# Four-layer decoder trunk on eight cores: load and store order, the end of attention, the last tile in halves, and first projections ahead of the norm

**Profile.** The page is one execution under the profiler, slowest core; times in us unless marked ns, Lnnn a source line. Parts: engine busy times, 40 slices in busy tenths (PEclk is TensorE's granted clock), DMA queues, the critical chain, the costliest instruction groups (busy, mean ns, idle before and its releaser), DMA issues.

```text
span 3081.2 us, 45337 instructions; the slowest of 8 cores (3062.6 to 3081.2 us)
## 1 busy us (share of the span) xinstructions
PE 2956.8 (96%) x16749; PEld 1439.7 (47%) x16749; DVE 2026.0 (66%) x2222; ACT 1631.6 (53%) x2636; POOL 614.3 (20%) x507
## 2 busy tenths in 40 slices
PE   6999879999999999999999999999999987999997
PEld 3666534444444444444444444444466653444443
DVE  3455568749758888659658695685645556875963
ACT  4455575446534554446546644565456557544652
POOL 0000004304300014304300242242000000430430
PEclk9999999999999999999999999999999999999999
DMA  5211014534544654434453544445221101444463
GB/s 145 42 22 32 15 27 76 86 65 77 85 79 69 101 92 77 85 67 81 79 86 62 88 77 80 72 76 86 42 42 22 32 15 31 77 82 69 80 133 93
DMA packets 50904, 211.42 MB, mean 69 GB/s; under 512 B 5888, under 2 KB 6016, under 8 KB 49664
## 3 DMA queue, kind: packets, MB, share of 16 engines
q0 software_dynamic: 46080, 191.39, 36.6%
q1 hardware_dynamic: 3744, 15.03, 1.5%
q10 hardware_dynamic: 864, 2.10, 0.2%
HBM read 391.47 MB, written 8.39 MB: 130 GB/s over the span
## 4 chain that ended last, share of the span: by engine, by line
PE 87%; DVE 4%; ACT 4%; issue 2%; DMA 2%; DVEq 0%; ACTq 0%; SPq 0%; POOLq 0%
PE PS L641 39%; PE PS L675 20%; PE PS L736 9%; PE PS L745 6%; PE PS L836 3%; PE PS L617 2%; PE PS L784 2%; PE PS L875 2%; PE PS L767 1%; PE PS L706 1%; PE PS L601 1%; DVE TB L1430 1%; DMA X<-xT 1%; DVE TB L1491 1%; ACT SQ L1095 0%
## 5 line engine op out<-in xcount | busy, mean ns | idle before, releaser
L641 PE MATMUL PS<-XN,WB 128*128 128x512 bf16 x5632 | 1221.0, 379 | 8.5 <-DVE TB L1353 5.8
L641 PEld LDWEIGHTS PS<-XN,WB 128*128 128x128 bf16 x5632 | 551.0, 98 | 675.0 <-issue 12.7
L675 PE MATMUL PS<-BIG,WB 128*128 128x512 bf16 x2816 | 613.7, 379 | 0.0
L1353 DVE SCALAR_TENSOR_TENSOR TB<-PS,DWV,TB 128x1023 f32<-128x1023 f32 x352 | 450.6, 1280 | 197.8 <-ACT TB L1013 190.8
L1605 POOL TENSOR_TENSOR BIG<-TB 128x1024 bf16<-128x1024 f32 x176 | 435.9, 2477 | 683.1 <-ACT TB L988 617.2
L1356 DVE SCALAR_TENSOR_TENSOR TB<-PS,DWV,TB 128x1022 f32<-128x1022 f32 x352 | 451.0, 1281 | 37.5 <-DVE TB L1353 0.9
L675 PEld LDWEIGHTS PS<-BIG,WB 128*128 128x128 bf16 x2816 | 275.6, 98 | 332.2
L1013 ACT ACTIVATE TB<-PS,DWV 128x1024 f32<-128x1024 f32 (+1 forms) x352 | 390.1, 1108 | 0.1
L736 PE MATMUL PS<-XN,WB 128*128 128x512 bf16 x1536 | 369.7, 386 | 13.3 <-DVE XN L1269 4.7
L1319 DVE TENSOR_TENSOR TB<-TB 128x512 f32<-128x512 f32 x114 | 78.8, 691 | 269.9 <-ACT TB L973 269.7
L1011 ACT ACTIVATE TB<-PS,HC,DWV 128x1 f32<-128x1 f32 x352 | 104.3, 346 | 234.3 <-PE PS L641 229.3
(11 more groups left out here) (102 smaller groups left out, 2492.0 us busy)
## 6 DMA issues: line engine op xcount, KB each, us to landing
WB<-wup POOLq DMA_DIRECT2D x176, 512.0 KB, 5.2
WB<-wdn POOLq DMA_DIRECT2D x64, 704.0 KB, 6.6
WB<-wqkv POOLq DMA_DIRECT2D x24, 768.0 KB, 8.0
WB<-cwin POOLq DMA_DIRECT2D x16, 768.0 KB, 7.5
WB<-cwout POOLq DMA_DIRECT2D x16, 512.0 KB, 5.7
WB<-pwout POOLq DMA_DIRECT2D x16, 512.0 KB, 5.3
X<-xT SPq DMA_DIRECT2D x4, 1024.0 KB, 28.4
yT<-X SPq DMA_DIRECT2D x4, 1024.0 KB, 13.2
```

Of the source, the lines that this page charges most:

```text
L641: ins = e.matmul(PS[2 * s3 + tt], lhsT=WB[:, lo:lo + 128], rhs=XN[:, xo:xo + 512], start=(kc == 0), stop=(kc == 7))
L675: ins = e.matmul(PS[BK[("dn", l, t, m)]], lhsT=WB[:, lo:lo + 128], rhs=BIG[:, io:io + 512], start=(n == 0), stop=(n == 21))
L1353: e.scalar_tensor_tensor(out=TB[:, o + 1:o + 1024], in0=ps[:, 0:1023], scalar=DWV[:, dwo + 1:dwo + 2], in1=TB[:, o + 1:o + 1024], op0=ALU. ...
```

**Timings so far.**

- times, us: 3080.64, 3193.75, 3210.59 (median 3193.75)
- profiled execution, us: 3082.74
- its span, slowest core, us: 3081.2 (cores 3062.6 to 3081.2)
- granted clock by core: 0.992 to 0.996
- PE busy: 2956.8 us, 96%
- DVE busy: 2026.0 us, 66%
- ACT busy: 1631.6 us, 53%
- chain that ended last: PE 87%, DVE 4%, ACT 4%, issue 2%, DMA 2%

**Reference program.**

```python
# BATCH 8, SEQ 2048, D_MODEL 1024, DEPTH 4; layers 0 and 3 attention, 1 gated short conv, 2 pooling
def rms_norm(x, g):
    y = x * lax.rsqrt(jnp.mean(x * x, axis=-1, keepdims=True) + RMS_EPS)
    return y * g

def dilated_attention_mixer(x, w_qkv, w_o):
    # w_qkv (1024, 3 groups * 3 * 512), 8 heads of 64 a group; w_o (512, 1024)
    qkv = (x @ w_qkv).reshape(b, s, 3, 3, 8, 64)
    for g, (window, dilation) in enumerate(((128, 1), (512, 4), (2048, 16))):
        o, lse = dilated_group_attention(qkv[:, :, g, 0], qkv[:, :, g, 1], qkv[:, :, g, 2], slopes_g, window, dilation)
        ...
    wts = softmax(stack(lses), axis=0)
    return einsum("gbsh,gbshc->bshc", wts, stack(outs)).reshape(b, s, 512) @ w_o

def conv_ffn(x, w_up, w_dw, w_down):     # w_up (1024, 5632), w_down (2816, 1024)
    h = causal_depthwise_conv(x @ w_up, w_dw)
    g, u = split(h, 2)
    return (silu(g) * u) @ w_down

for i in range(4):
    x = x + rms_norm(mixer_i(rms_norm(x, g[i, 0])), g[i, 1])
    x = x + rms_norm(conv_ffn(rms_norm(x, g[i, 2])), g[i, 3])
```

**Modification.** Four things. (1) At the start: the first 512 tokens are scaled by the norm's weights alone as they arrive (`raw`), and the queries and keys of pass 0 are projected from that (`raw_proj`); the product is multiplied by the norm's factor when it leaves PSUM (`evict_raw`), while XN is written anew with the normed values for the other projections. The first three weight loads wait for other pieces of X than before, and the loads of tokens 1024 to 2047 wait for the second weight block. (2) In attention: the projections of passes 3, 4 and 10 are dealt otherwise, pass 10 now holding its own value projections. (3) At attention's end: the last den/mix of pass 11 and the squares come one to three output blocks later; the output blocks 4 to 7 of tile 3 are run each behind one tile of the up projection; and `by_vector` hands the scaling of blocks 5 to 7 of tile 1 from ScalarE to VectorE. (4) At the end: the down projections 5 to 7 of the last tile are done in two halves of 256 tokens, with a root, scaling, residual and store for each half.

```diff
...
-        return [("pj",) + x for x in u]
+        return [("pj",) + x for x in u[2 if (l, t) == (0, 0) else 0:]]
...
-        out += S0 + Q0 + [("dist",)] + A0 + S1[:4]
-        out += deal(tile(0), [(0, S1[4:]), (1, Q1), (2, A1[:1]), (3, A1[1:2]), (4, A1[2:3]), (5, A1[3:]), (6, S2[:4])])
+
+        for c in range(8):
+            out += [("raw", c), S0[c], Q0[c]]
+        out += [("pjr", c) for c in range(8)] + [Q0[8], ("dist",), ("evr",)] + A0 + S1[:4]
+        out += deal(tile(0), [(0, S1[4:]), (1, Q1), (2, A1[:1]), (3, A1[1:2]), (4, A1[2:3]), (5, A1[3:] + S2[:4])])
...
-    fill = {0: [(2, u) for u in per_pass(2)[6:]], 1: [(3, u) for u in per_pass(3)], 2: [(4, u) for u in per_pass(4)[:6]], 3: [(4, u) for u in per_pass(4)[6:]],
-            10: [(11, u) for u in per_pass(11)[:6]]}
-    for k in range(4, 10):
+    qk3, v3 = [(3, u) for u in per_pass(3)[:8]], [(3, u) for u in per_pass(3)[8:]]
+    four = [(4, u) for u in per_pass(4)]
+    fill = {0: [(2, u) for u in per_pass(2)[6:]], 1: qk3, 2: v3 + four[:4], 3: four[4:]}
+    for k in range(4, 9):
         fill[k] = [(k + 1, u) for u in per_pass(k + 1)]
+
+    fill[9] = [(10, u) for u in per_pass(10) if u[0] == "q"]
+    fill[10] = [(10, u) for u in per_pass(10) if u[0] == "v"] + [(11, u) for u in per_pass(11)[:6]]
...
+        if k == 10:
+            at = [0, 1, 2, 3, 5, 7, 9, 11, 13, 15]
...
-    out += o(1, 1) + q1(1, 0) + p(0, 0) + pv(7) + o(1, 2) + q1(1, 1) + [("den", k, 3)] + p(0, 1) + [("first",)]
-
-    out += o(1, 3) + q1(1, 2) + [("mix", k, 3)] + squares(0, 0, 1)
-    out += o(1, 4) + q1(1, 3) + sums(0, 0, 1) + p(0, 2)
-    out += o(1, 5) + q1(1, 4) + squares(0, 2, 3) + p(0, 3)
-    out += o(1, 6) + q1(1, 5) + sums(0, 2, 3)
-    out += o(1, 7) + q1(1, 6) + squares(0, 4, 5)
+    out += o(1, 1) + q1(1, 0) + pv(7) + p(0, 0) + o(1, 2) + q1(1, 1) + p(0, 1) + [("first",)]
+
+    out += o(1, 3) + q1(1, 2) + p(0, 2)
+    out += o(1, 4) + q1(1, 3) + squares(0, 0, 1) + p(0, 3)
+    out += o(1, 5) + q1(1, 4) + sums(0, 0, 1) + [("den", k, 3), ("mix", k, 3)]
+    out += o(1, 6) + q1(1, 5) + squares(0, 2, 3)
+    out += o(1, 7) + sums(0, 2, 3) + q1(1, 6) + squares(0, 4, 5)
...
-    for m in range(1, 6):
-        out += o(3, m) + q1(3, m - 1) + (a(1, m) if m < 4 else [])
+    for m in range(1, 4):
+        out += o(3, m) + q1(3, m - 1) + a(1, m)
     return out
+
+
+def by_vector(l, j, t, m):
+
+    return l % 3 == 0 and j == 1 and (t == 0 or (t, m) in ((1, 5), (1, 6), (1, 7)))
...
-                d[h].post(l, 3, 2, [(0, 14), (1, 14), (2, 15)], root=13)
-                for m in range(7):
-                    d[h].put(2 * m + 2 if m < 5 else m + 9, ("Q", l, 3, 3, m))
+                for m in range(5):
+                    d[h].put(2 * m + 2, ("Q", l, 3, 3, m))
...
+            def last_sum(c, x):
+
+                k = (3, 3, 3)
+                if c == 0:
+                    take(6 + x, "act", ("rs",) + k + (x,))
+                u = k + (c,) if c < 5 else k + (c, x)
+                w.wait_ge(*T.at("act", ("sqo",) + u))
+                o = 256 * x if c < 5 else 0
+                e.matmul(PS[6 + x][:, 0:256], lhsT=ONES[:, :], rhs=SB512[QB[u]][:, o:o + 256], start=(c == 0), stop=(c == 7)).then_inc(
...
+                if first:
+
+                    for n, (q, tt) in enumerate(((0, 0), (1, 0), (0, 1), (1, 1))):
+                        tile(q, tt)
+                        BK[("pr", l, 3, 4 + n)] = 7
+                        attn_out(l, 3, 4 + n)
+                        square_sum(l, 1, 3, 3 + n)
...
+                def half(m, x, ks):
+
+                    wn, woff = wo[m]
+                    if ks[0] == 0:
+                        take(mm_bank(("dn", 3, 3, m, x)), "act", ("sqo", 3, 3, 3, m, x))
+                    for n in ks:
+                        lo = woff + n * 128
+                        io = n * 1024 + 512 + 256 * x
+                        ins = e.matmul(PS[BK[("dn", 3, 3, m, x)]][:, 0:256], lhsT=WB[:, lo:lo + 128], rhs=BIG[:, io:io + 256], start=(n == 0), stop=(n == 21))
+                    if n == 21:
+                        ins.then_inc(*T.up("pe", ("dn", 3, 3, m, x), ("w", wn)))
                 for n, (m, tt) in enumerate(DOWN):
                     t = 2 * h + tt
+                    if l == 3 and h and n == 13:
+                        half(5, 0, range(22))
+                        side([("M", 3, 3, 2)])
+                        half(6, 0, range(22))
+                        last_sum(5, 0)
+                        half(7, 0, range(22))
+                        last_sum(6, 0)
+                        half(5, 1, range(8))
+                        last_sum(7, 0)
+                        half(5, 1, range(8, 22))
+                        half(6, 1, range(22))
+                        last_sum(5, 1)
+                        half(7, 1, range(22))
+                        last_sum(6, 1)
+                        last_sum(7, 1)
+                        return
...
+                def raw_proj(kc):
+
+                    if kc == 0:
+                        wts[0] = next_w("wqkv%d" % l, ORDER[0][1] * 4 + ORDER[0][0])
+                    wn, woff = wts[0]
+                    w.wait_ge(*T.at("dve", ("raw", kc)))
+                    for wh in range(2):
+                        b = 6 + wh
+                        BK[(l, 0, "q", wh, 0)] = b
+                        if kc == 0:
+                            take(b, "dve", ("evr", wh))
+                        lo = woff + kc * 384 + wh * 128
+                        ins = e.matmul(PS[b], lhsT=WB[:, lo:lo + 128], rhs=XN[:, kc * S:kc * S + 512], start=(kc == 0), stop=(kc == 7))
+                    ins.then_inc(*T.up("pe", ("pjr", kc), ("w", wn)))
...
+            def half_root(x):
+                k = (3, 3, 3)
+                if x == 0:
+                    i = rn[0] % 2
+                    RS[k] = rs(i)
+                    hold(("rs", i), "dve", ("post", 3, 3, 3, 3, 1))
+                r = RS[k][:, 256 * x:256 * x + 256]
+                w.wait_ge(*T.at("pe", ("st",) + k + (x,)))
+                e.activation(out=r, in_=PS[6 + x][:, 0:256], func=AF.Ln, scale=1.0 / 1024.0, bias=EPS).then_inc(*T.up("act", ("rs",) + k + (x,)))
+                w.wait_ge(*T.at("act", ("rs",) + k + (x,)))
+                e.activation(out=r, in_=r, func=AF.Exp, scale=-0.5).then_inc(*T.up("act", ("rstd",) + k + (x,)))
...
+                def raw(c):
+
+                    if c == 0:
+                        w.wait_ge(*T.at("cstg", "c"))
+                    w.wait_ge(*T.at(*arrival(c, 0)))
+                    e.tensor_scalar(out=xns(c, 0), in0=xs(c, 0), scalar1=GV[:, c:c + 1], scalar2=None, op0=ALU.mult).then_inc(*T.up("dve", ("raw", c)))
+
+                def evict_raw():
+
+                    base = set_of(0)
+                    Dl = DIL[ORDER[0][1]]
+                    nu = 512 // Dl
+                    w.wait_ge(*T.at("act", ("rstd", 0, 0, 0)))
+                    w.wait_ge(*T.at("pe", ("pjr", 7)))
+                    for wh in range(2):
+                        o = base + (KO if wh else QO)
+                        ov = BIG[:, o:o + S].rearrange("p (r u) -> p r u", r=Dl)[:, :, 0:nu]
+                        iv = PS[BK[(l, 0, "q", wh, 0)]].rearrange("p (u r) -> p r u", r=Dl)
+                        e.tensor_tensor(out=ov, in0=iv, in1=RS[(0, 0, 0)].rearrange("p (u r) -> p r u", r=Dl), op=ALU.mult).then_inc(
+                            *T.up("dve", ("evr", wh), *([("k", l, 0, 0)] if wh else [])))
...
-                def first_tile(m):
-
-                    if m == 0:
+                def scaled(t, m):
+
+                    if (t, m) == (0, 0):
                         w.wait_ge(*T.at("dve", ("msk", l, 10, 7)))
                         w.wait_ge(*T.at("act", ("mexp", l, 23)))
                     go = (l * 4 + 1) * 8
-                    w.wait_ge(*T.at("act", ("sqo", l, 1, 0, m)))
-                    e.tensor_scalar(out=hs(l, 1, 0, m), in0=PS[BK[("pr", l, 0, m)]], scalar1=GV[:, go + m:go + m + 1], scalar2=None, op0=ALU.mult).then_inc(
-                        *T.up("dve", ("hs", l, 1, 0, m)))
+                    w.wait_ge(*T.at("act", ("sqo", l, 1, t, m)))
+                    e.tensor_scalar(out=hs(l, 1, t, m), in0=PS[BK[("pr", l, t, m)]], scalar1=GV[:, go + m:go + m + 1], scalar2=None, op0=ALU.mult).then_inc(
+                        *T.up("dve", ("hs", l, 1, t, m)))
...
-            side([("P", 3, 3, 2, 3)] + [("P", 3, 3, 3, k) for k in range(4)])
+            side([("P", 3, 3, 2, k) for k in range(4)])
+            for x in range(2):
+                for k in range(4):
+                    h2 = hs(3, 3, 3, 2 * k, 2)[:, :, 256 * x:256 * x + 256]
+                    r2 = RS[(3, 3, 3)][:, 256 * x:256 * x + 256].unsqueeze(1).broadcast_to([128, 2, 256])
+                    w.wait_ge(*T.at("act", ("rstd", 3, 3, 3, x)))
+                    e.tensor_tensor(out=h2, in0=h2, in1=r2, op=ALU.mult).then_inc(*T.up("dve", ("sc", 3, 3, 3, k, x)))
+                    w.wait_ge(*T.at("dve", ("sc", 3, 3, 3, k, x)))
```

(104 more changed lines are left out.)

4 lines of the change are left out of this document (3 added, 1 removed).

**Outcome.** The edit saved 0.59% of the run time.

The changed kernel takes 3062.07 us (median), the kernel before 3080.64 us: ratio 0.9941, 95% interval 0.9922 to 0.9961, about 18 us or 0.6% faster. That is the same by a bound of 2%, and lies beside the 3066 us of the forecast. (In two of the five executions behind each median, 3193.75 us among them, the cores of one die ran at a lower granted clock; the ratios, the traces and the times of the experiments are of the other executions.) The mean span of the eight cores fell from 3072.8 to 3054.9 us.

What follows compares the result with a forecast made beforehand. The prediction took TensorE to bound the kernel, busy 2956.8 of 3081.2 us. Terms 6 + 12 + 2 = 20 us, less a fifth, turned 3082.74 into about 3066 us; range 3048 to 3190 us.

Steps and rivals of the forecast that it cites:

- The total: Whole kernel: 20 us of gains less a fifth, 3082.74 to about 3066 us; within 2% given chance 0.93.
- the start's 6 us: Kernel start: early projections and a freed third weight block gain the 3.9 us wait and about half of 4.2.
- The reading of the third block: Kernel start: the third weight block is no longer behind the later X, so its 3.9 us wait is gained.
- Attention: 12 us forecast: Both attention layers: shorter TensorE waits for the softmax and the squares, 6 us a layer, 12 in all.
- The filling: Attention, pass 10: fuller filling may take 2 of the 10.2 us TensorE waits for VectorE's softmax part.
- The end of attention: Attention's output blocks and next norm: later squares with VectorE's help take half of 8.6 us of waits.
- The tail: 2 us forecast: Kernel end: halves let VectorE start about 2 us sooner; with a shorter last store 3 us, less perhaps 1.
- the 1 us for matmuls of 256 columns: Kernel end: the halved matmuls perhaps cost 1 us, taken off the 3 us gained there.
- The risk named: Attention's end: extra VectorE work and the held weight block push waits there, losing 10 us: 3092 us.

**Why the prediction was right, and which of its terms were not.**

**The main cause.** About two thirds of the 18 us come from the end of the two attention layers. There the output projection, its norm and the next norm run through ScalarE one after the other. Before, the roots of the last softmax denominators stood in ScalarE's order ahead of an output block's scaling and squares, and waited 1.62 us for VectorE's last accumulation, which VectorE did only behind a residual scaling and addition. Everything behind them was late, and TensorE stood for 3.44 us at a sum of squares; it was then granted half the clock (0.50 from 406 to 412 us), so that two output blocks of four matmuls took 1.91 us instead of 1.02. Every core had such a stretch in both layers. With only the order of the plan changed (the accumulation ahead of that residual, the denominators two to three output blocks later, the squares one) the longest wait is 2.36 us, and the clock fell behind it on four of the eight cores in layer 0 and on one in layer 3; this alone made the two attention ends 3.8 and 3.9 us shorter and the kernel 7.1 us faster (ratio 0.9977, interval 0.9965 to 0.9988). Which of these moves removed the wait was not run by itself. Three blocks' scaling moved from ScalarE to VectorE and four output blocks laid between up-projection tiles gave another 2.9 and 2.3 us. These two were not run apart either, but the traces split them: the last output block ahead of the up projection starts about 1 us sooner a layer than with the order alone, which is VectorE's part, and the rest comes behind it. All together the stretch from the first to the eighth load of up weights, in which attention ends, lasts 85.2 and 85.1 us on the mean of the cores instead of 91.9 and 91.3 (90.4 to 91.9 in the five traces with the old end).

What brings the clock down the rows show: it fell behind TensorE's idling. The Trainium skill, Advanced Engine Details and Errata, section Clock Domains, says that TensorE's clock is gated to 1.2 GHz when the array idles. The trace agrees: a block takes 1.91 us at the lower of the two levels, 1.2 GHz, behind the idling, and 1.02 at 2.4 GHz.

**The total: right.** Forecast was 3066 us, half a per cent faster and within 2%; measured were 3062.07, ratio 0.9941. The reading that TensorE bounds the kernel, is idle for 124 us in all, and gains only at the edges and in two layers, held. But the sum came out by errors that cancel: the start's 6 us were not there, the attention layers gave some 5 us more than their 12, the tail 1 more than its 2, and 1.7 us came back in layer 3. That it landed 4 us from the measured time is luck.

**The start: 6 us forecast, none measured.** The step was: projections done ahead of the norm and a third weight block no longer held back save the 3.9 us wait for that block and half of the 4.2 us behind the normed activations. With the start's part alone the kernel took as long as before (ratio 1.0, interval 0.9987 to 1.0012). TensorE's three waits of the first 75 us sum to 23.2 us before and 23.9 after on the slowest core: the 16 matmuls done early only led to an earlier stop at the next block. The reading of the third block was wrong as well: its load stayed held behind X of tokens 512 to 1023 and was issued at 28.6 us instead of 29.0. It landed at 37.5 instead of 42.3, and its wait did go, but the first block's load, now held too, cost 8.5 us, and the normed activations 5.5 instead of 4.2. When the first weight block was loaded at once, its wait of 8.7 us vanished and one of 10.2 us for the second block stood in its place, the time again unchanged (1.0003, interval 0.9992 to 1.0013). The DMA engines are busy for 94% of the first 40 us before, and bring 244 GB/s; after, with loads held behind one another, 85% and 193 GB/s. So in every order that was run the start went by when tokens and weight blocks landed. Which of the waits now laid on the loads costs the most was not tried, nor the early projections under the old order of loads: that they can save nothing is not shown.

**Attention: 12 us forecast, 18 measured in its stretches.** The filling was put at 2 us a layer and gave 3.0 and 2.4 in passes 9 to 11, with 0.6 a layer lost in the passes before them, so 17 us net; alone it made the kernel 0.14% faster (interval 0.02 to 0.25%). The way was not the one forecast: the waits for VectorE's part in the passes did not shrink by 2 us but grew from 10.2 to 12.7 over the whole of attention, and were shorter only in this stretch (6.7 to 5.4 us). About half of the gain was the clock: this stretch was granted 0.98 before and 1.00 after, and the one core that had 1.00 there before, in layer 3, took 73.3 us where the others took 74.8 to 75.0. The end of attention was put at 4 us a layer, half of the waits behind the squares, and gave 6.7 and 6.2 (6.1 and 5.6 against the mean of the five traces with the old end). This term counted half of the idle rows and left out what an idle stretch does to the matmuls behind it; on the slowest core it also left out a stop of 2.6 us at VectorE's first convolution taps, which is no longer there.

**What came back.** The rest of layer 3's ConvFFN is 1.7 us longer in the whole change and 1.6 us with attention's end changed alone, but not longer with its order alone (395.7). The other traces with the old attention's end have up to 396.7 us there, so a part may be scatter. TensorE's one stop in this stretch, for a block of up weights or for VectorE, is 2.6 us on the mean of the cores in both of the longer ones, and 1.3 to 2.0 in the others. Why it grew was not tried.

**The tail: 2 us forecast, 3.0 measured.** The forecast had VectorE starting 2 us sooner and 1 us lost to matmuls of 256 columns. In fact VectorE's closing chain starts 3.5 us sooner against TensorE's work (its distance from the last weight load is 18.2 us instead of 21.7), since the root of the tile before the last is taken inside the halves; it lasts 21.1 us instead of 20.2, because twice as many instructions of half the width cost more; and the last store ends about half a microsecond sooner behind it. The halved matmuls are not on the path: after, VectorE works from its start to the end with no wait. Before, the two were nearly level: the chain that ended last ran through TensorE's last down projections, and VectorE, just done with the tile before, waited 0.28 us for the last root. So the 1 us for matmuls of 256 columns was not paid, and the cost of the halves lay in VectorE instead. Alone this part made the kernel 0.12% faster (interval 0.0 to 0.24%); the tail is 41.9 or 42.0 us on every core of it against 44.9 to 45.2.

**The risk named: not seen.** That the moved work would push waits into attention's end and cost 10 us did not come true. The forecast had VectorE near its limit at attention's end. From 395 to 415 us it was busy for 7.99 and 7.35 of each 10 us before, ScalarE for 8.10 and 8.03; after, both are close to full (8.75 and 9.62 beside 9.43 and 9.47), and TensorE's waits there are shorter all the same: from the first to the eighth load of up weights in layer 0 they sum to 10.1 us instead of 13.9 on the mean of the cores. (The rest of the 6.7 us that this stretch lost is matmuls at the lower clock, by subtraction.)

**What to carry to other kernels.**

Where several engines walk one plan in order, look for the piece that is not ready when its turn comes: moving a few entries of the plan by a few places was worth more than the 16 matmuls done early. Price a wait of TensorE with the slow matmuls behind it, not only by its idle row; a core that happened to keep its clock in the same stretch gives the price. Where the transfers set the pace, work done ahead of time may only move the idle time; add up the waits of the stretch before and after, whatever their names.

**What the runs showed of the hardware that was not expected.**

- The same idling does not bring the clock down on every core. At attention's end in layer 0, behind the 3.44 us wait, the granted clock fell on all eight cores, and cores 0, 1, 3, 5 and 7 each ran at least one slow block (1.78 to 1.91 us). With only the plan's order changed, behind a 2.36 us wait, cores 0, 1, 3 and 4 kept 1.00, while it fell on cores 2, 5, 6 and 7 (blocks of 1.91 us on core 5 and 1.69 on core 7).
- A slow block need not cost anything: on core 5 with only the plan's order changed one took 1.91 us, the wait behind it was 0.26 us instead of 1.55, and the stretch lasted 87.4 us, no longer than the 87.1 and 87.4 of cores 1 and 3.
- VectorE's scaling and adding on 128x1024 fp32 takes 1.23 us an instruction, on 128x512 0.69 us. Halving the width thus costs about 12% (2 x 0.69 against 1.23) by the records, and the closing chain, half of which was halved, takes 21.1 us instead of 20.2.
